# The order of the decay product and the state's decay on VectorE in a bidirectional chunked scan

## The diff under test

In the loop of the scan on VectorE, mix of unit u = 4y + q + 2 is emitted ahead of state_decay in the places q = 1 and q = 2, where it was behind it. In the other places there is no state_decay, and nothing changes there; TensorE's, ScalarE's and GpSimd's lists are as before.

```diff
                 for y in range(40):
                     g, k = y // 10 + 1, y % 10
                     for q in range(4):
+                        u = 4 * y + q + 2
+                        if u < 160:
+                            mix(u)
                         if q == 1 and g < 4:
                             state_decay(g, k, 1)
                         if q == 2 and g < 4:
                             state_decay(g, k, 0)
-                        u = 4 * y + q + 2
-                        if u < 160:
-                            mix(u)
                         if q == 0 and y:
                             gate(y - 1)
                         if q == 1:
```

## What the kernel has to compute

```python
dA = dtc * A                                   # chunks of 128 tokens
cs = cumsum(dA, axis=2)
decay = exp(where(mask, cs[l] - cs[s], -inf))  # per head, 128 x 128
CB = einsum("bclgn,bcsgn->bclsg", Cc, Bc)
y_diag = einsum("bclsg,bclsgr,bcsgr,bcsgrp->bclgrp", CB, decay, dtc, xc)
states = einsum("bclgn,bclgr,bclgrp->bcgrpn", Bc, exp(cs_end - cs) * dtc, xc)
h_next = h * exp(cs_end) + states              # the state's decay, then the addition
y_off = einsum("bclgn,bcgrpn,bclgr->bclgrp", Cc, h_start, exp(cs))
y = y_diag + y_off
```

## Baseline

| what | value |
| --- | --- |
| median of 3 runs | 2853.43 us |
| the profiled execution's own time | 2851.26 us |
| its span, slowest core (2839.1 to 2849.5 over the cores) | 2849.5 us |
| busy TensorE / VectorE / ScalarE / GpSimd | 87% / 41% / 37% / 14% |
| scan of the first SSD layer with state work, 330 to 540 us: TensorE / VectorE / ScalarE / GpSimd busy, of 210 us | 172.37 / 173.83 / 122.64 / 88.39 us |
| the same scan's end, without state work, 540 to 610 us, of 70 us | 58.92 / 45.27 / 33.16 / 9.38 us |

### Its profile

How to read it: one execution, slowest core, us unless ns; L and a number is a source line. 1 busy time by engine, 2 the same in 40 slices (tenths; PEclk the granted TensorE clock), 3 DMA queues, 4 the chain that set the end, 5 groups by cost and what they waited for, 6 DMA issues and landing times.

```text
span 2849.5 us, 45675 instructions; the slowest of 8 cores (2839.1 to 2849.5 us)
## 1 busy us (share of the span) xinstructions
PE 2485.4 (87%) x16709; PEld 1347.5 (47%) x17006; DVE 1181.1 (41%) x1716; ACT 1047.2 (37%) x1437; POOL 409.1 (14%) x542
## 2 busy tenths in 40 slices
PE   1799888888999979799998897888989997979998
PEld 1455444444555524355554544444445553435554
DVE  0565488742431041432025637886343203133302
ACT  1665565531421041522035655654242104152201
POOL 1001444210011000011100034441001100000000
PEclk9899899999999999999999999999999999989999
DMA  9222411117466430377842223111246653013442
GB/s 196 48 45 49 93 64 57 50 40 120 91 116 117 82 85 8 52 118 115 143 90 44 50 56 79 64 57 35 56 72 118 119 96 100 1 30 60 63 64 90
DMA packets 69046, 215.96 MB, mean 76 GB/s; under 512 B 7776, under 2 KB 10208, under 8 KB 68832
## 3 DMA queue, kind: packets, MB, share of 16 engines
q0 software_dynamic: 42912, 151.28, 32.1%
q1 hardware_dynamic: 25920, 61.74, 6.2%
HBM read 332.78 MB, written 31.46 MB: 128 GB/s over the span
## 4 chain that ended last, share of the span: by engine, by line
PE 74%; DVE 9%; issue 7%; ACT 6%; DMA 3%; another core or an unknown queue 0%; DVEq 0%; ACTq 0%; POOL 0%; SPq 0%; POOLq 0%
PE pa L443 69%; PE pm L443 5%; DVE arena L1232 4%; DVE arena L1229 2%; ACT arena L1165 2%; ACT arena L944 1%; DMA arena<-ada_w 1%; DMA arena<-ssd_w_out 1%; DVE arena L1309 1%; DVE arena L1414 1%; DMA arena<-xT 1%; ACT arena L917 1%; ACT arena L926 1%; DVE arena L1470 0%
## 5 line engine op out<-in xcount | busy, mean ns | idle before, releaser
L443 PE MATMUL pa<-arena 128*128 128x512 bf16 (+4 forms) x14065 | 2297.0, 320 | 170.1 <-DVE arena L1232 91.2
L443 PEld LDWEIGHTS pa<-arena 128*128 128x128 bf16 (+2 forms) x14354 | 1228.8, 100 | 1213.9 <-issue 361.4
L1232 DVE TENSOR_TENSOR arena<-arena 128x512 bf16<-128x512 bf16 (+5 forms) x568 | 415.1, 740 | 516.5 <-ACT arena L973 372.5
L1229 DVE SCALAR_TENSOR_TENSOR arena<-pa,arena 128x1279 f32<-128x1279 f32 (+3 forms) x164 | 203.6, 1256 | 541.8 <-PE pa L443 481.2
L443 PE MATMUL pm<-arena 128*128 128x2 bf16 (+3 forms) x2644 | 246.3, 217 | 183.3 <-DMA arena<-ada_w 42.8
L926 ACT ACTIVATE arena<-arena 128x1280 bf16<-128x1280 f32 (+1 forms) x90 | 94.8, 1053 | 662.5 <-DVE arena L1229 653.3
L973 ACT ACTIVATE arena<-pa 128x1280 f32<-128x1280 f32 x128 | 158.0, 1237 | 394.0 <-PE pa L443 394.0
L1165 ACT ACTIVATE arena<-pa 128x512 bf16<-128x512 f32 x320 | 190.7, 597 | 247.6 <-PE pa L443 178.6
L443 PEld LDWEIGHTS pm<-arena 128*128 128x128 bf16 x2652 | 130.3, 98 | 277.3 <-issue 242.4
L1232 DVE TENSOR_TENSOR arena<-pa,arena 128x512 bf16<-128x512 f32 (+3 forms) x308 | 196.8, 639 | 125.3 <-PE pa L443 124.9
L1229 DVE SCALAR_TENSOR_TENSOR arena<-arena 128x512 f32<-128x512 f32 (+4 forms) x294 | 183.6, 687 | 122.8 <-ACT arena L936 54.0
(11 more groups left out here) (42 smaller groups left out, 328.0 us busy)
## 6 DMA issues: line engine op xcount, KB each, us to landing
arena<-mlp_w POOLq DMA_DIRECT2D x128, 512.0 KB, 7.3
arena<-ada_w POOLq DMA_DIRECT2D x96, 512.0 KB, 5.8
st_out<-arena SPq DMA_DIRECT2D x80, 256.0 KB, 2.1
arena<-ssd_w_in POOLq DMA_DIRECT2D x32, 512.0 KB, 6.2
arena<-xT SPq DMA_DIRECT2D x16, 640.0 KB, 7.1
arena<-ssd_w_out POOLq DMA_DIRECT2D x16, 512.0 KB, 11.7
arena<-dftA SPq DMA_DIRECT2D x16, 512.0 KB, 9.4
x_spill<-arena SPq DMA_DIRECT2D x8, 640.0 KB, 9.0
```

What stands on the lines that cost most here:

```text
L443: return pe.matmul(out, lhsT, rhs, start=start, stop=stop, skip_group_check=True)
L1229: return dve.scalar_tensor_tensor(out=out, in0=in0, scalar=scalar, in1=in1, op0=op0, op1=op1)
L1232: return dve.tensor_tensor(out=out, in0=in0, in1=in1, op=op)
```

## A guess before measuring

The prediction took a serial loop in the two SSD layers' scan, with no engine full, as the bound. 60 x 0.6 = 36 us, taken as 30 us, gave 2883 us, range 2864 to 2896; chance of slower 0.88.

## On the chip

The edit cost 0.92% of the run time.

The changed kernel takes 2881.59 us, the median of 4 runs (from 2878.85), against 2852.05 us of before, the median of 4: a ratio of 1.0092, 95% interval [1.0067, 1.0118]. It is slower by 0.9%, some 26 us by the ratio and 29.5 us by the medians.

A forecast was written before the change was run, and what follows sets the result against it.

The forecast's parts named there:

- a serial loop sets the pace of the scan: In the scan of the two SSD layers no engine is full; a loop through TensorE, ScalarE and VectorE takes 6.93 us a chunk.
- the decay cost the loop nothing before: On VectorE the state's decay (0.68 us) runs while ScalarE makes the exponential; behind the product, TensorE resumes about 0.6 us later.
- one path, the late eviction: VectorE's eviction of O into yo moves from 433.80 to about 434.4, so TensorE's next O starts about 0.6 us later.
- the second decay of a step is delayed without harm: In the scan, a chunk's second decay is delayed too, but comes before TensorE wants it; no cost was put on it.
- 60 steps times 0.6 us: State decays run inside the loop in 30 of 40 chunks of each of two layers, 0.6 us each: 36 us.
- the cut: Where VectorE multiplies by the norm weight it is backlogged and the swap costs less: 30 us taken, not 36.
- The named way to the other side: Later decays push GpSimd's multiplication behind VectorE's 1.10 us product: 0.67 us a chunk back, 40 us, about 2849 us; faster 0.06, same 0.06.

## Afterwards

### Why the prediction was right

The cause of the slowdown, shown: in the scan, VectorE works through its list in program order, and the change lets it wait for ScalarE's exponential before it does a decay of the state whose input lay ready. TensorE needs that decay for its addition to the state, and then needs the eviction of O (C times the start state) that stands behind the decay; it gets both later. A steady chunk step went from 6.93 to 7.52 us, with the same work on every engine. With the first decay of a step alone put behind the product the kernel took 1.0101 times the time of before, against 1.0092 for the whole change; with the second alone, 1.0026.

- The forecast said that a serial loop sets the pace of the scan: eviction of O, TensorE's next O and segment sums, ScalarE's exponential, VectorE's product, the next eviction. Right. With the eviction moved ahead of the product in the kernel of before, the same operations took 28 us less, and a steady step 6.33 us.
- It said that the decay cost the loop nothing before, as it ran during the exponential, and would cost 0.6 us behind the product. Right: 0.59 us in a steady step. But it named one path, the late eviction, and there are two. It even said that TensorE uses each decay ahead of the product that now overtakes it, and put no wait on that. In the changed kernel TensorE waits 0.87 us for the decay itself and then 0.21 us for the eviction. With the changed kernel's eviction moved to the front, the second wait went and the first stayed, at 0.88 us; the steady step was 7.19 us. So against the kernel before, 0.33 of the 0.59 us go when the eviction is early, and 0.26 us stay with the late decay alone. That is not the whole price of a late decay, since before the eviction held TensorE anyway: with the eviction ahead of the product in both, a step took 6.33 us with the decay at the front and 7.19 us with it behind the product, 0.86 us more.
- It said that the second decay of a step is delayed without harm. Right for a steady step of the changed kernel, which takes 7.52 us with the first decay alone behind the product and with both; wrong by itself, where the second decay alone cost 0.19 us in a steady step and 4.9 us in 28 steps of the first scan, in which the whole change cost 14.3 us. A product that met GpSimd's multiplication took 1.14 us there, and TensorE waited 0.41 us for the decay behind it. It was wrong also where VectorE multiplies by the norm weight, as the next point shows.
- The sum was 60 steps times 0.6 us, 36 us, cut to 30 us because VectorE would be backlogged in the steps with the norm weight and the swap would cost less there. Measured are 0.51 us a step on average in the first scan; for 60 steps that is 31 us, and the two scans of one core grew by 26.2 us. The size of the cut was about right, but its reason did not hold, so that 30 us came out so near is in part luck. Of those 28 steps, the 14 in which such a weighting begins or that stand right behind one lost 7.4 us together, and the other 14 lost 6.9 us. Of the five pairs of steps with a weighting of 512 columns, three went up by 1.3 to 1.4 us (15.65 to 17.08 us in one), no less than two steady steps, and two went down by 0.3 to 0.5 us. What the forecast had in mind is seen with the first decay alone put behind the product: the same three pairs went up by 0.72 to 0.73 us only. The second decay, taken to be free, adds the rest there: in such a step of the changed kernel TensorE waits 0.79 us for it.
- The two pairs that went down differ in TensorE's clock. Before the change their second steps had a mean granted clock of 0.82: TensorE had stood idle 2.19 us behind the weighting, and then the clock fell from 2.4 to 1.2 GHz for a part of the step. The second step of a like pair had the same idle time of 2.19 us and kept a clock of 1.00. After the change the two steps had 1.00; the idle time was 0.86 us there, and whether that kept the clock up is not shown. These are the first of the two and the like one, before (windows: the step, its us, busy us of TensorE, its weight loads, VectorE, ScalarE and GpSimd, then TensorE's clock, DMA share, GB/s):

```profile
370.85:380.08 9.23, 6.98 (x59) 3.51 (x56) 6.88 (x13) 4.34 (x9) 3.30 (x3) 0.82 0.16 59
444.88:453.33 8.45, 5.66 (x59) 3.21 (x56) 6.82 (x13) 4.23 (x9) 3.13 (x3) 1.00 0.17 63
```

  By an estimate from these rows, with 8.45 us in place of 9.23 and 9.57 us before, the two pairs would have gone up by 0.5 and 0.7 us. Four weightings in a row (L1470) take 1.95 us after the change in place of 2.70 us before; they do so in all five pairs, and so do not tell the pairs apart. Why the other three pairs rose more is open.
- The named way to the other side was that the product which takes 1.10 us beside GpSimd would be freed of it. It did not happen: one steady step later GpSimd still starts at 433.24 us and the product at 433.46 us, again for 1.10 us, and the mean of the products from 340 to 600 us is 620 ns before and after. A later decay delays TensorE's addition, and by that GpSimd's multiplication, but it delays the product by as much: it starts 0.22 us behind GpSimd's multiplication, where before it was 0.21 us.

The Trainium skill, in "Perfetto Trace Analysis", section "Optimization Strategy" (of the part on performance opportunities), says to look at the gaps of an engine, find what releases them, and make that start sooner. This case agrees: TensorE and VectorE were each busy 82 to 83% of the stretch from 330 to 540 us (172.37 and 173.83 of 210 us), and what paid was TensorE's gap of 0.55 us a step and its releaser, the eviction: with that moved ahead of the product in the kernel before, the time fell to 2824.08 us.

### What to carry to other kernels

On an engine that takes its list in order, put what has its inputs ready, and what another engine's loop waits for, ahead of an operation that must still wait for its input; an order is judged by which wait each operation hides, and not by busy time. Follow a delay through all that stands behind it in the list: here the decay held TensorE and so did the eviction after it, and curing one of the two won back 0.33 of 0.59 us. The place where one swap loses 0.6 us a step may also be the place where another gains as much: with the eviction, and not the decay, moved past the product, the kernel before ran in 2824.08 in place of some 2852 us. Before comparing single steps of two runs, look at their granted clock.

### What the runs showed of the hardware

A bf16 product of two SBUF tiles on VectorE, 128x512, took 0.42 us alone and 1.10 to 1.14 us where it began some 0.2 us behind a GpSimd multiplication; where it began 0.16 us ahead of one it took 0.42 us, and GpSimd took 1.15 in place of 1.04 us. VectorE's operations that read PSUM kept their 0.68 to 0.70 us beside GpSimd. The Trainium skill, in "Perfetto Trace Analysis", section "Optimizing Scalar/DVE Operations", says that the two engines share a port to SBUF, which some VectorE operations hold as an exclusive lock; these rows agree in kind with one waiting for the other, and no run here separates the mechanism. Not expected was that the two halves of the change would cost 13.0 and 4.9 us alone and 14.3 us together in 28 steps; the overlap of VectorE's product with GpSimd's multiplication that the second half alone brings, and both together do not, is seen in the traces.

TensorE's granted clock fell in some steps and not in others that began alike: before the change, after an idle time of 2.19 us, 21 matmuls took 3.49 and 3.78 us in steps with a mean clock of 0.82, and 2.26 us in one with 1.00.
